# Half-array score matmuls with a key bias in heads 3 to 7 of a differential attention

## What was changed

In heads 3 to 7 each map's score matmul contracts only its own 64 rows: partitions 0 to 63 for the first map, 64 to 127 for the second. The ALiBi term of the key comes in as a per-partition bias of the exponential, made by GpSimd for each head; the query's term cancels in the softmax. Keys that were shut out by the extra rows are now shut out by a second copy of the odd tiles' values, multiplied by 0 or 1 (`Vo`), with its column of ones treated alike. From step 238 on, scores are issued in twos: at every even T those of T+2 and of T+3, ahead of the products of T. The loads of position rows for queries end after head 2.

```diff
+    Vo = AA.take([128, NPAIR, 130], BF16)
+    kb = [AA.take([128, 4, NT], F32) for _ in range(2)]
...
+    HAUG = 3
...
             t_kv.on(e.tensor_copy(out=Vg[:, 4 * c:4 * c + 4, 0:128], in_=bk.rearrange("p (j d) -> p j d", j=4)))
+            if h >= HAUG:
+                t_kv.on(e.tensor_scalar(out=Vo[:, 2 * c:2 * c + 2, 0:128], in0=bk.rearrange("p (j d) -> p j d", j=4)[:, 1:4:2, :],
+                                        scalar1=fe, scalar2=None, op0=ALU.mult))
...
+        def key_bias(h):
+            sl = 2.0 ** -(h + 1)
+            if h >= 2:
+                e.wait_ge(t_e.h, 80 * (h - 1))
+            for m in range(4):
+                t_kb.on(e.tensor_scalar(out=kb[h % 2][:, m, :], in0=pp[:, PP_KPOS:PP_KPOS + NT], scalar1=pp[:, PP_Q512 + m:PP_Q512 + m + 1],
+                                        scalar2=sl, op0=ALU.subtract, op1=ALU.mult))
...
             for a in range(2):
                 KTx, QTx = (KTb, QTb) if a else (KTa, QTa)
+                if h >= HAUG:
+                    KTx, QTx = KTx[64 * a:64 * a + 64], QTx[64 * a:64 * a + 64]
                 bk = bank(2 * (T % 2) + a)
...
+                vals = Vo[:, i // 2, 0:129] if h >= HAUG and i == 8 * m + 2 * u + 1 else Vg[:, i, 0:129]
...
         for T in range(640):
-            if T + 2 < 640:
+            if T + 2 < 80 * HAUG:
                 scores(T + 2)
+            elif T % 2 == 0 and T + 2 < 640:
+                scores(T + 2)
+                scores(T + 3)
             if T and masked(T - 1):
                 diagonal(T - 1)
...
-            t_e.on(e.activation(out=Pb[T % 3][:, :, c0:512], in_=psum[:, 2 * (T % 2):2 * (T % 2) + 2, c0:512],
-                                func=AF.Exp, scale=0.125))
+            if h >= HAUG:
+                if m == 0 and i == 0:
+                    e.wait_ge(t_kb.h, 4 * (h - HAUG + 1))
+                t_e.on(e.activation(out=Pb[T % 3][:, :, c0:512], in_=psum[:, 2 * (T % 2):2 * (T % 2) + 2, c0:512],
+                                    func=AF.Exp, scale=0.125, bias=kb[h % 2][:, m, i:i + 1]))
+            else:
+                t_e.on(e.activation(out=Pb[T % 3][:, :, c0:512], in_=psum[:, 2 * (T % 2):2 * (T % 2) + 2, c0:512],
+                                    func=AF.Exp, scale=0.125))
```

More of the change, by code:

```diff
@@ L555, in emit @@
     t_one = sig('t_one')
+    t_vo = sig('t_vo')
+    t_kb = sig('t_kb')
     t_pj = sig('t_pj')
@@ L572, in kv @@
     def kv(h, b):
-        return 32 * h + sum(1 if x[0] == 'v' else 2 for x in BLK[:b + 1])
+        return 32 * h + 8 * max(0, h - HAUG) + sum(1 if x[0] == 'v' and h < HAUG else 2 for x in BLK[:b + 1])
     def kvn(h, name):
@@ L1017, in mask @@
                                     channel_multiplier=-1))
-        for h in range(8):
+        def key_bias(h):
[5 more added lines that the diff above has]
+                                        scalar2=sl, op0=ALU.subtract, op1=ALU.mult))
+        for h in range(8):
+            if h == 1:
+                e.wait_ge(m_t.h, 64)
+                e.wait_ge(m_o[0].h, 16 * 32)
+                e.wait_ge(m_o[1].h, 16 * 32)
+                t_vo.on(e.tensor_copy(out=Vo[:, :, 128:129], in_=fe.unsqueeze(1).broadcast_to([128, NPAIR, 1])))
             if 0 < h < 7:
@@ L1023, in attn_pool @@
                 load_wd(e, h + 1)
+            if HAUG <= h + 1 < 8:
+                key_bias(h + 1)
             for m in range(4):
@@ L1026, in attn_pool @@
                     mask(80 * h + MEND[m] - 8 + i - 8 * m)
-                if h < 7:
+                if h + 1 < HAUG:
                     e.wait_ge(t_s.h, 80 * h + MEND[m])
                     load_qaug(e, h + 1, m)
-                elif m == 0:
+                elif h == 7 and m == 0:
                     load_wm(e, 0, range(3))
-                elif m == 2:
+                elif h == 7 and m == 2:
                     load_wm(e, 0, (3,))
@@ L1040, in scores @@
                 e.wait_ge(t_kv.h, kvn(h, 'q%d' % m))
-                e.wait_ge(qaug_ld[m].h, 32 * (h + 1))
+                if h < HAUG:
+                    e.wait_ge(qaug_ld[m].h, 32 * (h + 1))
             if i % 4 == 0 and i // 8 == m:
@@ L1061, in products @@
                 e.wait_ge(t_one.h, 1)
+            if T == 80 * HAUG:
+                e.wait_ge(t_vo.h, 1)
             if i == 0 and hm:
@@ L1070, in products @@
                         e.wait_ge(t_oc.h, 3 * hm)
-                    ins = e.matmul(oreg(a, u), lhsT=Pb[T % 3][:, a, u * 128:(u + 1) * 128], rhs=Vg[:, i, 0:129],
+                    ins = e.matmul(oreg(a, u), lhsT=Pb[T % 3][:, a, u * 128:(u + 1) * 128], rhs=vals,
                                    start=(i == 0 and (u == u0 or (u == 3 and a == 0))), stop=(i == 8 * m + 2 * u + 1),
@@ L1289, in merge_pe @@
                     if it == 1 and j == 3:
-                        e.wait_ge(t_kv.h, 256)
+                        e.wait_ge(t_kv.h, kv(7, 19))
                     for kc in range(8):
```

## The program it belongs to

```python
def diff_attention(q, k, v, lam, lam_init, norm_g):
    # q, k: 8 heads x 2 maps x 64 dims; v: 8 heads x 128 dims
    ...
        dist = qpos[:, None] - key_pos[None, :]
        causal = dist >= 0
        bias = -slopes[:, None, None] * dist.astype(f32)   # slopes 2^-1 ... 2^-8
        s = jnp.einsum('bhmqd,bhmkd->bhmqk', qb, k) + bias[None, :, None]
        s = jnp.where(causal, s, -jnp.inf)
        p = jax.nn.softmax(s, axis=-1)
        a = p[:, :, 0] - lam_full * p[:, :, 1]
        return jnp.einsum('bhqk,bhkd->bhqd', a, vf)
```

## Where the time went without the edit

| what | value |
|---|---|
| median of 3 runs | 1932.85 us |
| profiled execution's own time | 1936.26 us |
| its span (slowest core) | 1935.2 us |
| TensorE busy with matmuls | 1840.0 us, 95% |
| ScalarE busy | 1010.4 us, 52% |
| VectorE busy | 849.4 us, 44% |
| GpSimd busy | 502.9 us, 26% |
| exponentials (L1117) | 640, 562.2 us busy |
| score matmuls (L1049) | 1280, 339.5 us busy |
| products (L1071) | 4096, 332.1 us busy |

### Its profile

The page is one execution under the profiler, slowest core; times in us unless marked ns, Lnnn a source line. Parts: engine busy times, 40 slices in busy tenths (PEclk is TensorE's granted clock), DMA queues, the critical chain, the costliest instruction groups (busy, mean ns, idle before and its releaser), DMA issues.

```text
span 1935.2 us, 43482 instructions; the slowest of 8 cores (1920.1 to 1935.2 us)
## 1 busy us (share of the span) xinstructions
PE 1840.0 (95%) x14818; PEld 1153.9 (60%) x14818; DVE 849.4 (44%) x1614; ACT 1010.4 (52%) x1631; POOL 502.9 (26%) x861
## 2 busy tenths in 40 slices
PE   3699999999999999999999999999999999999998
PEld 3578778867666666767676766444444444444443
DVE  5867677754444444453535352222235030312216
ACT  5676666657676767777676768211134303021134
POOL 2246565630111111101111010222211605143240
PEclk9699999999999999999999999999999999999999
DMA  9721531220101010100001010322168522222004
GB/s 245 199 45 30 85 60 28 47 37 8 24 7 21 10 21 10 21 10 16 16 5 27 4 24 13 69 44 34 32 161 188 91 41 44 44 44 44 1 12 163
DMA packets 103523, 97.96 MB, mean 51 GB/s; under 512 B 74936, under 2 KB 75704, under 8 KB 103184
## 3 DMA queue, kind: packets, MB, share of 16 engines
q0 software_dynamic: 22528, 41.74, 13.4%
q1 hardware_dynamic: 80784, 53.44, 10.8%
HBM read 111.97 MB, written 8.39 MB: 62 GB/s over the span
## 4 chain that ended last, share of the span: by engine, by line
PE 88%; DVE 5%; DMA 3%; issue 2%; ACT 1%; POOL 0%; DVEq 0%; SPq 0%; ACTq 0%; POOLq 0%
PE psum L1298 11%; PE psum L1455 11%; PE psum L1443 11%; PE psum L1049 11%; PE psum L1071 11%; PE psum L676 6%; PE psum L673 5%; PE psum L795 5%; PE psum L482 4%; PE psum L1369 3%; PE psum L678 3%; PE psum L812 2%; DMA big<-xl 2%; DMA big<-big 1%; PE psum L1082 1%
## 5 line engine op out<-in xcount | busy, mean ns | idle before, releaser
L1117 ACT ACTIVATE big<-psum 128x1024 bf16<-128x1024 f32 (+3 forms) x640 | 562.2, 896 | 217.4 <-PE psum L1049 138.2
L1049 PE MATMUL psum<-big 128*128 128x512 bf16 (+3 forms) x1280 | 339.5, 347 | 2.9 <-ACT big L1117 2.8
L1071 PE MATMUL psum<-big 128*128 128x129 bf16 x4096 | 332.1, 220 | 0.0
L1071 PEld LDWEIGHTS psum<-big 128*128 128x128 bf16 x4096 | 274.7, 98 | 89.1 <-issue 0.6
L1466 ACT ACTIVATE big<-psum 128x512 f32<-128x512 f32 x128 | 76.5, 597 | 308.5 <-PE psum L1443 305.7
L1016 POOL TENSOR_SCALAR_AFFINE_SELECT big<-big 128x256 bf16<-128x256 bf16 x128 | 55.6, 434 | 695.4 <-ACT big L1117 695.3
L1492 DVE TENSOR_TENSOR big<-psum,big 128x512 f32<-128x512 f32 x128 | 88.4, 690 | 335.0 <-PE psum L1455 335.0
L1298 PE MATMUL psum<-big 128*128 128x512 bf16 x1024 | 222.1, 379 | 0.0
L1443 PE MATMUL psum<-big 128*128 128x512 bf16 x1024 | 221.7, 379 | 0.0
L1455 PE MATMUL psum<-big 128*128 128x512 bf16 x1024 | 221.7, 379 | 0.0
L1418 POOL TENSOR_TENSOR big<-big 128x512 bf16<-128x512 f32 x128 | 133.5, 1044 | 194.4 <-ACT big L1466 194.4
(11 more groups left out here) (141 smaller groups left out, 2182.3 us busy)
## 6 DMA issues: line engine op xcount, KB each, us to landing
big<-xl SPq DMA_DIRECT2D x48, 512.0 KB, 10.4
big<-w POOLq DMA_DIRECT2D x8, 2048.0 KB, 15.6
big<-w_blk POOLq DMA_DIRECT2D x48, 256.0 KB, 4.9
out<-big SPq DMA_DIRECT2D x16, 512.0 KB, 2.7
big<-w_vo POOLq DMA_DIRECT2D x8, 512.0 KB, 12.1
big<-w_am POOLq DMA_DIRECT2D x16, 256.0 KB, 6.4
big<-big SPq DMA_TRANSPOSE x172, 2.4
big<-vb SPq DMA_DIRECT2D x5, 512.0 KB, 8.8
```

Of the source, the lines that this page charges most:

```text
L1049: ins = e.matmul(bk[:, c0:512], lhsT=KTx[:, i * 128:(i + 1) * 128], rhs=QTx[:, m * 512 + c0:(m + 1) * 512], start=True, stop=True)
L1071: ins = e.matmul(oreg(a, u), lhsT=Pb[T % 3][:, a, u * 128:(u + 1) * 128], rhs=Vg[:, i, 0:129], start=(i == 0 and (u == u0 or (u == 3 and a ...
L1117: t_e.on(e.activation(out=Pb[T % 3][:, :, c0:512], in_=psum[:, 2 * (T % 2):2 * (T % 2) + 2, c0:512], func=AF.Exp, scale=0.125))
```

## Measured

The kernel now needs 2.1% more time.

The kernel after takes 1972.56 us (median of 8 runs, 1969.63 to 1974.38); the ratio to the kernel before, run beside it (1930.96 us), is 1.0214, 95% interval [1.0202, 1.0226]: 41 us slower. The forecast was 1956 us with a range from 1930 to 1988. Executions in which one die's cores showed a lower granted clock are left out of every median and ratio here.

The account below looks back on a forecast made before the run. TensorE was taken to bound full-width tiles, 5.27 us per four; a 5.3 us ring with ScalarE plus 0.2 us of switching replaces that. Full groups +15 us, narrowing groups +8 us, sum +23: 1956 us, range 1930 to 1988.

Parts of the forecast that it names:

- sum of +23 us: Whole kernel: 15 us lost in full groups plus 8 us in narrowing groups, giving 1956 us.
- halves of the array that do not overlap: Score pairs in 64-row halves: without overlap the ring grows by 0.44 us, to about 1990 us for the kernel.
- TensorE bounds the kernel before: Full-width tiles before: four key tiles take 5.27 us of TensorE; ScalarE needs 4.1 us.
- A ring of about 5.3 us: Four tiles, scores in twos: TensorE 2.62, first tile to ScalarE 0.22 + 0.32, two exponentials 2.05, release 0.1 us.
- Two exponentials take 2.05 us on the ring: ScalarE's part of the four-tile loop: two exponentials before TensorE can be released, 2.05 us.
- TensorE's part of the ring: From score T+3 up to the next pair: 0.22 + 2 x 0.45 + 7 x 0.215 = 2.62 us.
- changes of the array's mode: Switching between half and whole array: 0.2 us allowed per ring, on top of its 5.3 us.
- A first tile reaches ScalarE after 0.54: Link from TensorE's scores to ScalarE's exponential: 0.22 + 0.32 us for the pair's first tile.
- TensorE is released after 0.1: Link back from ScalarE: 0.1 us after the two exponentials until TensorE goes on.
- Full groups lose 0.25 us, diagonal ones 0.2: Groups of four tiles, heads 3 to 7: 60 full x 0.25 = 15 us; 40 narrowing at 0.2 each, 8 us.
- The halves save 0.22 us for each step's scores: Score pairs, if both 64-row halves run at once: 0.87 us less per four tiles, 70 to 80 us of TensorE's work.
- The other side: TensorE's waiting is absorbed and a third of the removed 75 us arrives: 1908 us; chance of faster 0.13.

## Afterwards

### Why the forecast held, and which of its terms were off

The forecast had the direction and the mechanism, but its sum of +23 us fell short of the measured +41. The top of its range, 1988 us, lies next to the 1990 us that it gave for halves of the array that do not overlap. They did overlap, so it was the width of the range, and not the sum, that took in the result.

The main cause of the 41 us is the order of the scores. Issuing them in twos, alone, on the kernel before and with no instruction added, took 1965.64 us against 1930.90: 35 us. Putting them back in single order, with the rest of the change kept, gave back 19 us. The scores of T+3 reuse the PSUM banks that the exponential of T+1 reads, and stand ahead of the products of T in TensorE's queue; so TensorE holds back products that are ready, then ScalarE stands while TensorE projects.

- *TensorE bounds the kernel before, and four full steps cost 5.27 us.* True: 5.26 us as a mean over all full-width steps of heads 3 to 7, where TensorE waited for the exponential three times, 0.7 us in all.
- *A ring of about 5.3 us takes the place of TensorE's own work.* Right as a mechanism: in the kernel after TensorE waited 121 times for the exponential, 56.8 us in all. Its work in one group was 5.09 us, the ring 5.70.
- *Two exponentials take 2.05 us on the ring.* They took 2.12. Two errors nearly cancel here: the forecast left out that the added bias operand makes each exponential 88 ns longer, at 1024 and at 256 elements alike (1024 to 1112, 385 to 473), and that the second starts 0.1 us before the recorded end of the first. Without the operand, and with it the key's ALiBi term, two took 1.96 and the kernel after took 1957.68 us, 14 less. The Trainium skill, "ScalarE: Activation LUTs", section What ACT_TABLE_LOAD costs, says that a per-partition pointer operand adds about 93 ns to an activation; the trace has 85 to 88.
- *TensorE's part of the ring is 2.62 us, and changes of the array's mode come to 0.2 on top, 2.82 in all.* It was 2.89. With single order each change cost 0.10 us, into the half array and out of it. The Trainium skill, "TensorEngine Tiling (Array Packing)", section Key Properties, has a drain at such a change; the trace shows the 0.10 us, but not whether it is a drain or the weight load (0.10 us as well) that no longer runs ahead of its matmul.
- *A first tile reaches ScalarE after 0.54, and TensorE is released after 0.1.* 0.54 and 0.15.
- *Full groups lose 0.25 us, diagonal ones 0.2.* They lost 0.46 and 0.34, and 60 and 40 of them make the 41 us; this is the term of the sum that was mis-sized. On the ring of a full group the exponentials, the release and TensorE's part each took 0.05 to 0.07 more than forecast, 5.70 us against 5.51, and the fallen clock adds about 0.07 per group. For the diagonal groups the forecast had no ring worked out; the order alone cost them 0.31.
- *The halves save 0.22 us for each step's scores.* They run at once (two matmuls of 512 columns in 0.39 us, one alone in 0.38) and do, while streaming. With single order and everything else of the change kept, the kernel still took 1953.25 us, 22 more than before: the two mode changes of a step eat the saving at full width (0.43 against 0.44), exceed it on the diagonal (8 us over twenty stretches), and TensorE waits 7 us more for VectorE, mainly for the second copy of the values. Another 5 us are the clock: after waits of 2.0 us for that copy the granted clock fell to 0.50 (1.2 GHz), and four steps took 7.7 to 7.8 us instead of 6.24. Some 2 us are left unexplained.
- *The other side: the waits are absorbed and 1908 us result.* Nothing of that kind was seen.
- *The clock.* The forecast had no term for it. In the kernel after it fell three or four times on each core, behind waits of 1.6 to 1.8 us for the second copy of the values; four steps took 7.2 to 7.4 us instead of 6.10, about 4 of the 41 us.

The parts do not add: the order alone costs 35 us on the kernel before and 19 us on the kernel with the rest in, and the rest costs 22 us in single order and 6 in the twos. A likely reason, argued and not tested, is that the twos halve the number of mode changes and leave TensorE idle time in which half-array scores and drains hide; waits for VectorE were 26.7 us in single order and 12.9 in the twos.

### What to carry to other kernels

When instructions are regrouped on an in-order engine, follow the buffers, not the busy sums: list what the moved instruction waits for, what now stands behind it, and add up each loop through the other engine; the price of an operand added to an instruction on that loop counts nearly in full there (0.16 of 0.18 us), off the loop hardly at all. Packing two half-array matmuls pays only if the streaming saved exceeds two mode changes: here 0.22 us saved against 0.20 at 512 columns, and a loss at 128. Longer runs of half-array work should do better, which no run here tested. A wait can cost more than its length, if the clock is lower behind it. Before work is moved to shorten one loop, look at every buffer that it passes: a loop that was second may be only tenths of a microsecond shorter.

### What was not expected of the hardware

- An exponential with a per-partition bias operand took 85 to 88 ns more than one without, whatever its width: 1112 against 1024, 900 against 812, 683 against 598, 473 against 385 ns.
- Two 64-row score matmuls of 512 columns on the two halves of the array lasted 0.39 us together, one 128-row matmul 0.38.
- A change between whole and half array cost TensorE 0.10 us each way, at a granted clock of 1.00 (its 2.4 GHz level), the same at 512 and at 128 columns. The weight load of the first matmul behind a change started with it and not ahead of it.
- The granted clock fell from 1.00 to 0.50 (2.4 to 1.2 GHz) behind single waits of 1.6 to 2.0 us in the middle of dense work, and did not in the kernel before, which stood 1.9 us at the same places. With scores in twos and nothing else changed it did not fall in these heads either, the longest wait there being 1.4 us.
